# State products of the near steps one slot later, and one q copy on VectorE instead of ScalarE

### What is the reference?

```python
h = rms_norm(x, norm_in_g)
z, xbc, dt_raw, q, k, v, ga = jnp.split(h @ w_in, PROJ_SPLITS, axis=-1)
xbc = jax.nn.silu(depthwise_conv5(xbc) + conv_b)        # -> xs, Bm, Cm
dt = jax.nn.softplus(dt_raw + dt_bias)                  # two directions, 16 heads
# per chunk of 128 tokens, each direction:
states = jnp.einsum('bcsgn,bghcs,bcsghp->cbghpn', Bc, decay_states, X)   # X = xs * dt
def step(carry, inp):                                   # the scan over chunks
    st, dec = inp
    return dec[..., None, None] * carry + st, carry
# attention: 128 queries see 384 keys, with a bias, a sink and a softmax
logits = jnp.einsum('bqkgd,btkd->bkgqt', qb, kb) * scale + bias
```

### Which lines change?

In the near steps the first state product of a tile moves one slot back, to the second slot behind the transposes instead of the first; the second product, both sums, the whole sequence of tile u = 0, the sums of the decays, and what reads them (`dv_cs`, `ac_dec`, `po_dec`) move one slot with it. In step 32 the second scan starts in slot 8 instead of 7. The copy of the last q unit (q3, slot 12) goes from ScalarE to VectorE. No work is added or left out.

```diff
     def owned(t):
-        return out + [(NS - 1, 7)] if t == NS else out
+        return out + [(NS - 1, 8)] if t == NS else out
 # sp_backward
-                    if s - s0 in (3, 6):
+                    if s - s0 in (3, 7):          # store of the state
-                    if s == 4:
+                    if s == 5:
                         sp_Bt(NS - 1, (1,))
-                    if s == 7:
+                    if s == 8:
                         sp_Bt(NS - 1, (0,))
 # pe_backward
-                    if 1 <= s - s0 <= 6:
-                        u = 1 if s - s0 <= 3 else 0
-                        if s - s0 in (1, 4):
-                            pe_xT(cc, u)
-                        else:
-                            pe_st(cc, u, (s - s0 - 2) % 3)
+                    if s - s0 in (1, 5):
+                        pe_xT(cc, 1 if s - s0 == 1 else 0)
+                    if s - s0 in (3, 4):
+                        pe_st(cc, 1, s - s0 - 3)
+                    if s - s0 in (6, 7):
+                        pe_st(cc, 0, s - s0 - 6)
-                if s == 8 and t < NS:
+                if s == 9 and t < NS:
                     pe_cs(t)
 # ac_backward
-                if s in pu and pu[s] in ("q1", "q3"):
+                if s in pu and pu[s] == "q1":
                     ac_q(t, int(pu[s][1]))
-                    if s == 10:
+                    if s == 11:
                         ac_dec(t)
 # dv_backward
                     if s - s0 == 2:
                         dv_XX(cc, 1)
-                    if s - s0 in (3, 4):
-                        dv_Sadd(cc, 1, s - s0 - 3)
-                    if s - s0 == 5:
+                    if s - s0 in (4, 5):
+                        dv_Sadd(cc, 1, s - s0 - 4)
+                    if s - s0 == 6:
                         dv_XX(cc, 0)
-                    if s - s0 in (6, 7):
-                        dv_Sadd(cc, 0, s - s0 - 6)
+                    if s - s0 in (7, 8):
+                        dv_Sadd(cc, 0, s - s0 - 7)
-                    if s == 9:
+                    if s == 10:
                         dv_cs(t)
-                elif n in ("q0", "q2"):
+                elif n in ("q0", "q2", "q3"):
                     dv_q(t, int(n[1]))
-                if s == 11 and t < NF:
+                if s == 12 and t < NF:
                     dv_dec(t)
 # po_backward
-                    if s - s0 in (1, 5):
+                    if s - s0 in (1, 6):
                         po_S(cc, 1 if s - s0 == 1 else 0)
-                if s == 11 and own(t) and t < NS:
+                if s == 12 and own(t) and t < NS:
                     po_dec(t)
```

### What did one profiled run look like?

How to read it: one execution, slowest core, us unless ns; L and a number is a source line. 1 busy time by engine, 2 the same in 40 slices (tenths; PEclk the granted TensorE clock), 3 DMA queues, 4 the chain that set the end, 5 groups by cost and what they waited for, 6 DMA issues and landing times.

```text
span 1674.5 us, 53303 instructions; the slowest of 8 cores (1664.5 to 1674.5 us)
## 1 busy us (share of the span) xinstructions
PE 1470.7 (88%) x15728; PEld 998.8 (60%) x15728; DVE 1221.8 (73%) x2961; ACT 1167.4 (70%) x2633; POOL 661.2 (39%) x838
## 2 busy tenths in 40 slices
PE   0589888889999999999999967899999999999996
PEld 0477776777777777777777733444444444444443
DVE  2467666448888888888887765787888887888884
ACT  4566666548888888888887763666666766666764
POOL 2011110001222222222222222577677777677775
PEclk9799999999999999999999977899999999999997
DMA  8789997337988989899998799766766766777763
GB/s 233 205 200 283 261 276 167 77 93 148 195 211 202 197 208 207 198 204 201 206 204 169 173 222 224 208 164 173 183 173 191 179 166 167 184 177 193 178 162 101
DMA packets 489060, 316.62 MB, mean 189 GB/s; under 512 B 417712, under 2 KB 424208, under 8 KB 488080
## 3 DMA queue, kind: packets, MB, share of 16 engines
q1 hardware_dynamic: 488784, 313.22, 78.6%
HBM read 139.60 MB, written 72.88 MB: 127 GB/s over the span
## 4 chain that ended last, share of the span: by engine, by line
PE 52%; issue 13%; DVE 12%; ACT 9%; DMA 6%; SPq 5%; POOL 1%; DVEq 1%; ACTq 0%; POOLq 0%
PE PJ L594 19%; PE PJ L1603 9%; PE PJ L1621 5%; PE QP L756 4%; PE QP L1662 3%; DVE Lt L1816 3%; SPq L472 2%; PE PX L662 2%; DMA xf<-x 2%; PE PX L778 2%; PE QP L662 2%; PE QP L1649 2%; DVE y L1854 2%; DMA stg<-w_in 1%; DVE CBm L1806 1%
## 5 line engine op out<-in xcount | busy, mean ns | idle before, releaser
L594 PE MATMUL PJ<-hT,w_sb 128*128 128x256 bf16 x4128 | 495.3, 275 | 26.7 <-ACT xpad L906 12.0
L594 PEld LDWEIGHTS PJ<-hT,w_sb 128*128 128x128 bf16 x4128 | 398.0, 98 | 91.7 <-issue 36.5
L939 ACT ACTIVATE P<-LG,nm 128x384 bf16<-128x384 f32 (+1 forms) x512 | 305.9, 599 | 60.1 <-DVE nm L1189 42.2
L1189 DVE CUSTOM_DVE_ANT_0 LG<-QP,biasQ_sb,nsk 128x384 f32<-128x384 f32 (+1 forms) x512 | 287.8, 608 | 71.5 <-PE QP L756 60.8
L1603 PE MATMUL PJ<-wzg,hTc 128*128 128x512 bf16 x1024 | 247.4, 385 | 0.2 <-DMA hTc<-hTs 0.2
L1621 PE MATMUL PJ<-wo,catT 128*128 128x512 bf16 x1024 | 243.2, 382 | 0.5 <-DMA catT<-catbf 0.5
L1816 DVE SCALAR_TENSOR_TENSOR Lt<-QP,CBm 128x512 bf16<-128x512 f32 x256 | 175.6, 686 | 59.5 <-ACT QP L1725 51.5
L1603 PEld LDWEIGHTS PJ<-wzg,hTc 128*128 128x128 bf16 x1024 | 98.5, 98 | 116.6 <-issue 12.0
L1621 PEld LDWEIGHTS PJ<-wo,catT 128*128 128x128 bf16 x1024 | 99.0, 98 | 113.3 <-issue 4.1
L1725 ACT ACTIVATE QP<-QP 128x512 f32<-128x512 f32 x256 | 148.8, 582 | 16.7 <-PE QP L1662 16.6
L756 PE MATMUL QP<-KTz,QT 128*128 128x384 bf16 (+2 forms) x672 | 129.4, 292 | 18.2 <-DVE nm L1189 9.3
(11 more groups left out here) (165 smaller groups left out, 2939.5 us busy)
## 6 DMA issues: line engine op xcount, KB each, us to landing
xf<-x SPq DMA_DIRECT2D x64, 512.0 KB, 4.9
xr<-x SPq DMA_DIRECT2D x32, 512.0 KB, 4.9
os<-ob SPq DMA_DIRECT2D x31, 512.0 KB, 3.3
oc<-os SPq DMA_DIRECT2D x31, 512.0 KB, 5.4
out<-fin SPq DMA_DIRECT2D x31, 512.0 KB, 3.3
stg<-w_in SPq DMA_DIRECT2D x24, 512.0 KB, 6.4
xbcs<-xbcT SPq DMA_DIRECT2D x32, 384.0 KB, 3.8
xbc<-xbcs SPq DMA_DIRECT2D x32, 384.0 KB, 4.2
```

Of the source, the lines that this page charges most:

```text
L594: m = pe.matmul(out[:, c * 256:(c + 1) * 256].rearrange("p (a b) -> p a b", a=2), w_sb[:, kc, col + c * 128:col + (c + 1) * 128], hT[t % 3 ...
L939: ac.activation(P4[g % 3][:, (q % 2) * 2 + par, c0:384], LG[q % 4][:, par, c0:384], AF.Exp, scale=-1.0, bias=nm[m % 2][:, h:h + 1], accum_ ...
L1189: dv.tensor_tensor_reduce(out=LG[q % 4][:, par, c0:384], in0=QK[2 * (q % 2) + par][:, c0:384], in1=biasQ[:, h, c0:384], scale=-1.0, scalar ...
```

### What were the times without the change?

| what | value |
|---|---|
| time, median of three executions | 1677.71 us |
| the profiled execution: its own time, and its span | 1675.51 us, 1674.5 us |
| spans of the eight cores | 1664.5 to 1674.5 us |
| busy, share of the span: PE / DVE / ACT / POOL | 88% / 73% / 70% / 39% |
| PE's share of the chain that ended last | 52% |
| the seventeen near steps ahead of the last, step 32 | from about 350 to about 975 us |
| step 32 | about 975 to about 1020 us |

### What happened to the run time?

Change in run time: +0.8%.

The changed kernel took 1691.8 us, median of four executions, against 1678.0 for the kernel before: ratio 1.008, 95% interval 1.005 to 1.011. It became slower by 0.8%, 13.8 us, and lies outside the range that was given. In some executions the cores of a die ran at a lower granted clock and took some per cent longer; every ratio leaves them out, while the medians are over all executions, the 1709.0 us further down included, whose other three executions took 1705.6 to 1712.2 us.

A forecast was written before the change was run, and what follows sets the result against it. TensorE was taken to set the pace in near steps, busy 90.7 of 100 us; 18 + 6 - 2 = 22 us off 1677.7 gave about 1656 us, 8 times in 10 between 1644.5 and 1670.

The forecast's parts named there:

- the first state product waits 1.5 to 1.6 us for the weighting of x: TensorE in near steps: logit products and a 1.91 us x unit come between, removing 20.8 us of waits in 14 steps.
- 1.3 us per step of this are kept: Near steps, slots 1 to 8: VectorE has almost no idle time, so only 14 x 1.3 = 18 us stays gained.
- the q3 copy on VectorE 6 us: ScalarE reaches table load and first silu sooner, while VectorE idles there: 0.4 us per step, 14 x 0.4 = 6 us.
- 2 us of loss for step 32: Step 32's second scan starts a slot later, with waits for transposes and state store: 0 to 3 us lost, 2 counted.
- The way to the other side that was named, at 1681 us: VectorE with q3 limits the slots; 1.5 us return as logit and bank-copy waits, step 32 loses 4 us; no chance given.

The follow-up runs named there:

- the 1709.0 us further down: The changed kernel with only the q3 copy put back on ScalarE, so the state product shift without the q3 move: 1709.0 us, ratio 1.015 to the kernel before.

### Why was the prediction wrong?

The prediction was 1656 us, 22 us faster; the kernel became 13.8 us slower, 1691.8 against 1678.0. The main cause: the shift put VectorE's first sum of tile u = 0 behind a burst of its own work, and TensorE's second state product, which shares the PSUM bank that the sum reads, waited 1.85 us for it in each near step. With that one sum moved ahead of two logits and a copy, and the same work on every engine, the changed kernel took 1674.4 us, ratio 0.997 instead of 1.008: 19 us. With the group of decay operations moved out of the burst instead it took 1665.0 us, ratio 0.992: 27 us, of which about 8 can be a slower small operation, told below. With q3 left on ScalarE the same edit of the decay group took the ratio from 1.015 to 0.998, 29 us.

- The prediction said that the first state product waits 1.5 to 1.6 us for the weighting of x, 20.8 us in 14 steps, and that the change removes this wait. Right: that wait disappears from the trace.
- It said that 1.3 us per step of this are kept, 18 us in all. This is the step that failed, twice. First, it looked for new waits only at the logits and at the copies that free a bank. It even counted it as a gain that one sum falls later on VectorE, and did not ask who waits for that sum. In the new order the weighting at 670.26 us and the sum at 675.76 have 4.4 us of other work between them, while the product that the sum must read is issued at 672.28. Second, even without the collision the shift is worth 4 us and not 18, or 16 with the 2 us of loss that were allowed for step 32: with the shift and the later decay group, q3 on ScalarE, the kernel took 1677.0 us, ratio 0.998 (0.996 to 0.999). From VectorE's rows I take, averaged over twelve of the near steps, the stretch from the first logits of slot 1 to the end of the q2 copy of slot 11: 26.6 us before, with VectorE busy 24.6; with the shift free of the collision 26.1, busy 24.9. There were only 2.0 us of idle time of VectorE to be had, and the stretch became 0.5 us shorter. Outside it the step lengthened by about 0.35 us. There the first logits among the convolutions waited about 0.7 us for VectorE, where they had waited 0.5 us for the silu: in twelve steps the logits' waits for VectorE went from 6.6 to 14.0 us, and those for the silu from 5.8 to 1.0. Why no more of the 2.0 us was taken stays open.
- It gave the q3 copy on VectorE 6 us. The mechanism held and the size was half of what was measured: with q3 alone the kernel took 1668.0 us, ratio 0.993 (0.990 to 0.995), 12 us with an interval of 8 to 17. The wait for the silu was 5.8 us in twelve steps and went entirely, a step became 0.52 us shorter instead of 0.4, and there are 16 steps with a q3 unit where 14 were counted, so the trace accounts for 8 us. On top of the shift free of the collision it gave 10 us, 0.998 against 0.992. On top of the shift with its collision it gave 12 us, 1.015 against 1.008, but the clock has a part in that: among steps at full clock it is 41.6 against 41.0 us, 9 us in 16 steps.
- It allowed 2 us of loss for step 32. No run isolated step 32, but the rows are in line with it: from the last table load of ScalarE, at the start of step 32, to the end of the program the three kernels without the shift took 697.1 to 699.1 us, the traced execution before among them with 698.9, and the five with it took 700.6 to 705.6, that of the change 701.0.
- The way to the other side that was named, at 1681 us, had VectorE as the limit, with the 1.5 us coming back as other waits. That is near to what the shift without its collision did, at 1677.0 us. But it does not explain the loss here: q3 on VectorE, which it made a part of the load, made each of the three pairs of kernels faster, and moving one sum by a few places in VectorE's order, with no work changed, took 1691.8 us down to 1674.4. The collision was not among the ways that were named.

Taken one after the other by ratio: the shift without its collision -0.2%, the collision with all that follows from it +1.7%, q3 -0.7%, together +0.8%. The three differences make up the whole by the way they are taken; what supports them is that q3 gave -0.7% and -0.6% in the two other pairs as well.

A smaller part of the collision is a slower operation. dtv, 64 elements wide, the first of the decay operations, took 0.77 us in the changed kernel and 0.22 before, and it ended at 672.17 us, just as GpSimd's state multiply beside it ended at 672.09. It reads two operands from SBUF, as the multiply does; the weighting of x at the same time reads one from PSUM and kept its 1.23 us. The Trainium skill, page "SBUF — State Buffer", section "SBUF: two separate sides", says that a VectorE operation with two SBUF inputs and a GpSimd operation that reads SBUF take a shared port as an exclusive lock, and the later one blocks until the first is done; the trace agrees. With the shift alone there is one step in which dtv started later in the multiply, and it took only as long as the multiply still ran, and again ended 0.08 us behind it:

```profile
638.47 1.90 POOL L1363 TENSOR_TENSOR Sst<-Sst,EX 128x1024 f32<-128x1024 f32 x1
...
640.03 0.42 DVE L1120 SCALAR_TENSOR_TENSOR dtv<-tsm,usm 128x64 f32<-128x64 f32 x1
```

Moved by a slot, dtv took 0.22 us again. That is 0.55 us x 14 = 7.7 us, and it is about the size of what separates the two cures: 1674.4 us with only the sum moved, where dtv stays at 0.77, and 1665.0 with the decay group moved. No run changed dtv's time by itself.

Another part is the clock. With the whole change seven of the eight cores had one or two stretches of some 3 to 4 us at a granted clock of 0.50 in the near steps ahead of step 32; the kernel before and the three with the shift but without the 1.85-us wait had none. With the shift alone, where all cores had four or five of them, a step with one was 1.6 us longer than one without, 43.2 against 41.6, so they can account for some 6 to 8 of the 29 us that its cure gave. By the same price they are an estimated 2 to 3 us on those seven cores of the changed kernel.

The rest is the fixed order of one queue. The Trainium skill, page "PSUM — Partial Sum Buffer", section "Engine vs sequencer instructions", calls the queues of ScalarE, VectorE and GpSimd strict FIFO. The trace shows it: the product was there at 672.7 us, and its sum was not started until all that stood ahead of it on VectorE was done.

### What carries over to other kernels?

When a step is delayed by a slot to hide a wait, list for every instruction that moves who waits for it and what now stands ahead of it in its own engine's queue; a producer that falls behind a burst makes a new wait even if total work is unchanged. Before you remove a wait of one engine for a busy one, measure the idle time of the busy engine in that stretch: here it was 2.0 us of 26.6, and removing a wait of 1.5 us shortened the stretch by 0.5. Where two edits are bundled, try each alone: here the moved copy was worth 12 us and hid part of the 25 that the shift alone cost.

### What did the runs show of the hardware that was not expected?

- A 64-wide VectorE operation with two SBUF inputs took 0.77 us instead of 0.22 when it was started 1.2 us into a 1.90-us GpSimd multiply, in each of twelve steps, and 0.42 us when it was started 1.56 us into it; a 1024-wide one with an input in PSUM was not slowed by the same multiply.
- With the shift alone, TensorE idled 1.84 us at one point of a slot pair in every step, and in every third step the granted clock then fell to 0.50, the 1.2 GHz level, for some 3 to 4 us, which made the step 1.6 us longer (43.2 against 41.6). With q3 also on VectorE the wait was as long and the drops were rarer: one or two on seven of the eight cores, where the shift alone has four or five on each. Of the six kernels without that wait, the one before among them, five had none on any core, and one had a single drop on one core, behind its 1.61-us wait for the weighting. Why the drop follows the wait in some steps and not in others was not tried.
